# A pooling mixer whose memory parts are split during the product before it, with squares summed on TensorE

## The edit

- While the MLP's last product before the mixer runs, the eight memory chunks are loaded and split into the upper half of `in_hi` and `in_lo`, which is idle then. In the mixer only the products of keys and values are left; two tiles of keys come ahead of the norm's roots. Values leave by ScalarE (`mem_v_a`) and no longer by VectorE.
- The head norms of the keys move behind the mixer, between the tiles of the query product of the cross attention; the attention waits for the values where it uses them.
- Pooled chunks have buffers of their own (`pool_hi`, `pool_lo`), three in place of two for the sums, and sixteen zeros ahead of each row, so that a level of the window sum is one addition with no copy of the first columns.
- The window products stand behind chunks 2, 4, 6 and 7.
- An adder "pe" is new: a chunk's squares are summed over partitions by TensorE straight from the buffer of squares (`sum_part`), accumulated in the bank of the roots. All eight chunks of the norm behind the mixer, the last four of the norm ahead of it, and the last chunk of the six post-norms of the first block use it.

```diff
@@ -228,15 +232,31 @@
             self.square_slot[(r, c)] = (b, self.square_freed[b])
             self.square_freed[b] = self.added(r, c)
 
+    @staticmethod
+    def sum_parts(adders):
+
+        return [max(c for c, a in enumerate(adders) if c == 0 or a != "pe")] + [c for c, a in enumerate(adders) if c and a == "pe"]
+
     def added(self, r, c):
-        return ("added_p" if self.runs[r]["adders"][c] == "pool" else "added_v", (r, c))
-
-    def pre_norm(self, r, gain, x):
-        self.run(r, KD, S, "rstd_tok", "rstd", ["dve"] * KD, gain, x)
+        adder = self.runs[r]["adders"][c]
+        return ("summed", ("sq", r, c)) if adder == "pe" else ("added_p" if adder == "pool" else "added_v", (r, c))
+
+    def sum_part(self, r, group=None):
+
+        run = self.runs[r]
+        if run["begun"] == 0:
+            self.held[self.take(("roots", r), ("rooted", ("roots", r)), group)] = True
+        self.step("sum_part", r, run["begun"])
+        run["begun"] += 1
+
+    def pre_norm(self, r, gain, x, adders=["dve"] * KD):
+        self.run(r, KD, S, "rstd_tok", "rstd", adders, gain, x)
         self.norm_of[x] = r
 
     def roots(self, r, group=None):
-        self.take(("roots", r), ("rooted", ("roots", r)), group)
+        while self.runs[r]["begun"] < len(self.runs[r]["parts"]):
+            self.sum_part(r, group)
+        self.held[self.bank[("roots", r)]] = False
         self.root_before[r], self.last_root = self.last_root, r
         self.diagonal(r)
         self.step("roots", r)
...
@@ -327,20 +347,27 @@
                 yield
 
     def mem_keys(self, key, which, l, data, banks, first=0, count=KD):
+        yield from self.mem_key_tiles(key, which, l, data, banks, first, count)
+        if which == 1:
+            self.head_freed = [None] * 4
+            yield from self.mem_key_norms(key, which, l, banks)
+
+    def mem_key_tiles(self, key, which, l, data, banks, first=0, count=KD):
         w = ("w_xkv", "xa_w_kv_2")[which]
         p = Product((key, "keys"), w, l, KD, chunk_columns(P * first, count), key, data, "mem_k", MEM, group=2, made=which, half=first)
         for _ in self.product(p, banks):
             yield
-        if which == 1:
-            self.head_freed = [None] * 4
-            for h in range(0, X_HEADS, 2):
-                heads = [[2 * i, 2 * i + 1] for i in (h, h + 1)]
-                yield from self.head_norm(HeadNorm((key, "norm", h), (key, "keys"), "kT", heads, MEM, ("xa_k_norm_g_2", 2 * l), 1.0,
-                                                   "mem_now"), banks)
-
-    def mem_values(self, key, which, l, half, data, banks):
+
+    def mem_key_norms(self, key, which, l, banks):
+        for h in range(0, X_HEADS, 2):
+            heads = [[2 * i, 2 * i + 1] for i in (h, h + 1)]
+            yield from self.head_norm(HeadNorm((key, "norm", h), (key, "keys"), "kT", heads, MEM, ("xa_k_norm_g_2", 2 * l), 1.0,
+                                               "mem_now"), banks)
+            yield
+
+    def mem_values(self, key, which, l, half, data, banks, leave="mem_v"):
         w = ("w_xkv", "xa_w_kv_2")[which]
-        p = Product((key, "values", half), w, l, KD, ((D + MIX * half, MIX),), key, data, "mem_v", blocks=MB, made=which,
+        p = Product((key, "values", half), w, l, KD, ((D + MIX * half, MIX),), key, data, leave, blocks=MB, made=which,
                     half=half)
         for _ in self.product(p, banks):
             yield
...
@@ -490,7 +517,7 @@
 
     s.phase()
     post, key = ("post", 1, l, "mix"), ("mem", 0, l, 1)
-    s.run(post, KD, S, "rstd_tok", "rstd", ["dve"] * KD)
+    s.run(post, KD, S, "rstd_tok", "rstd", ["dve"] * (KD - 1) + ["pe"])
     out = Product(("w_out", l), "w_out", l, KD, chunk_columns(0, KD), turn, "in", "wide", gain=("g_mix_post", KD * l), post=post)
     s.run_product(out, None, s.mem_parts(key, 0, ("g_x_mem", KD * l), "mem"))
...
@@ -529,19 +556,24 @@
         norms = {m: HeadNorm((q.key, m), q.key, "qT", [[m - 3, m - 2], [m - 1, m]], S, ("xa_q_norm_g_2", 2 * l), X_D ** -0.5, "head_sq")
                  for m in (3, 7)}
         after, followers = s.with_head_norms(q, norm, norms)
-        s.run_product(q, norm, after=after)
+        key_norms, s.later = s.later, None
+        s.run_product(q, norm, key_norms, after=after)
+        for _ in key_norms or ():
+            pass
         s.drain(followers)
         ready = ("left_v", (norms[7].key, KD - 1))
     units = [dict(t=t, h=h, col=X_HEADS * t + h, turn=X_HEADS * t + h, first=True, finish=True, width=MEM)
              for t in range(TB) for h in range(X_HEADS)]
     a = Attend(("cross_a", which, l), "cross", units, 2, ready, l, which)
+    if which and l:
+        a.values = [("left_a", ((("mem", 1, l), "values", half), MB - 1)) for half in range(2)]
     s.attend(a)
     turn = ("cross_o", which, l)
     s.turn_tokens(turn, range(KD), ("left_v", (a.key, "finish", len(units) - 1)))
     new, n = ("x", 1 + which, l, "cross"), ("pre", 1 + which, l, "ffn")
     if which == 0:
         post = ("post", 1, l, "cross")
-        s.run(post, KD, S, "rstd_tok", "rstd", ["dve"] * KD)
+        s.run(post, KD, S, "rstd_tok", "rstd", ["dve"] * (KD - 1) + ["pe"])
         out = Product(("xo", which, l), w_o, l, KD, chunk_columns(0, KD), turn, "in", "wide", gain=(post_gain, KD * l), post=post)
         key, which, layer, gain = next_memory(l, 0)
         s.run_product(out, None, s.mem_parts(key, which, gain, "cross"))
...
@@ -563,7 +595,7 @@
                     after=s.last_tile() if half else None)
         s.run_product(p, None if half else norm)
         if half:
-            s.run(post, KD, S, "rstd_tok", "rstd", ["pool"] * (KD - 3) + ["dve"] * 3)
+            s.run(post, KD, S, "rstd_tok", "rstd", ["pool"] * (KD - 3) + ["dve"] * 2 + ["pe"])
         p = Product(("ffn_out", l, half), "w_ffn_out", l, n, chunk_columns(0, KD), made, "h", "ffn_out" if half else "ffn_first",
                     k0=a0, gain=("g_ffn_post", KD * l), post=post)
...
@@ -596,11 +628,13 @@
                     x_old=x, x_new=new)
         x = new
         if half and next_n:
-            s.pre_norm(next_n, None, new)
+            s.pre_norm(next_n, None, new, ["dve"] * 4 + ["pe"] * 4)
+            beside = s.mem_parts(("mem", 1, 1), 1, ("mem_norm_g_2", 0), "upper", after)
             last = {t: [(m, 1) for m in range(4)] for t, tile in enumerate(p.tiles) if tile["last"]}
             for tile, part in s.product(p, cut=last):
                 if p.tiles[tile]["last"]:
                     s.step("chunk", next_n, part[0], after)
+                next(beside, None)
         else:
             s.run_product(p)
     return next_n, x
...
@@ -608,23 +642,28 @@
 
 def pool_mixer(s, l, norm, x):
     s.phase()
+    s.step("pool_zeros")
     key = ("mem", 1, l)
-    memory = iter(s.mem_job(key, 1, l, ("mem_norm_g_2", 0), "mem", 0, None))
+    memory = chain(s.mem_key_tiles(key, 1, l, "upper", None),
+                   *(s.mem_values(key, 1, l, half, "upper", None, "mem_v_a") for half in range(2)))
+    next(memory)
+    next(memory)
     s.roots(norm)
-    next(memory, None)
-    next(memory, None)
+    next(memory)
     s.rows(norm)
     new, n = ("x", 2, l, "mix"), ("pre", 2, l, "x")
-    s.pre_norm(n, ("xattn_norm_g_2", KD * l), new)
+    s.pre_norm(n, ("xattn_norm_g_2", KD * l), new, ["pe"] * KD)
     src = ("pooled", l)
 
     def window(g):
-        p = Product(("window", g), "od_pool_w_2", 0, 2, chunk_columns(0, 2), src, "in", "window", k0=2 * g, src0=2 * g,
+        p = Product(("window", g), "od_pool_w_2", 0, 2, chunk_columns(0, 2), src, "pooled", "window", k0=2 * g, src0=2 * g,
                     gain=("od_scale_2", 2 * g), x_old=x, x_new=new, half=2 * g)
         for tile, part in s.product(p, cut={0: [(0, 1), (1, 1)]}):
             if part[0]:
                 for c in (2 * g, 2 * g + 1):
                     s.step("chunk", n, c, s.last_tile())
+        for c in (2 * g - 2, 2 * g - 1) if g else ():
+            s.sum_part(n)
 
     def sums(c):
         s.step("pool_h", l, norm, x, c)
@@ -632,30 +671,24 @@
         while width < POOL_WINDOWS[c // 2]:
             s.step("pool_sum", c, width)
             width *= 2
-            if width <= 4:
-                next(memory, None)
-
-    after = s.last_tile()
+
     sums(0)
     for c in range(KD):
+        if c + 1 < KD:
+            sums(c + 1)
+        next(memory, None)
         if c:
             s.step("pool_lo", src, c - 1)
-        if c + 1 < KD:
-            sums(c + 1)
-        s.step("pool_out", src, c, after)
+        next(memory, None)
+        s.step("pool_out", src, c)
         if c == KD - 1:
             s.step("pool_lo", src, c)
-        next(memory, None)
-        next(memory, None)
-        if c >= 5:
+        if c == KD - 2:
             for _ in memory:
                 pass
-            for g in {5: (0, 1), 6: (2,), 7: (3,)}[c]:
-                window(g)
-        if c == 5:
-            memory = s.mem_values(key, 1, l, 0, "mem", None)
```

(98 more changed lines are left out.)

## The computation

```python
POOL_WINDOWS = (2, 4, 8, 16)

def rms_norm(x, g):
    xf = x.astype(jnp.float32)
    y = xf * lax.rsqrt(jnp.mean(xf * xf, axis=-1, keepdims=True) + EPS)
    return (y * g.astype(jnp.float32)).astype(x.dtype)

def pool_mixer(h, pool_w, scale):
    B, S, D = h.shape
    hf = h.astype(jnp.float32)
    cs = jnp.pad(jnp.cumsum(hf, axis=1), ((0, 0), (1, 0), (0, 0)))
    t = jnp.arange(S)
    diffs = []
    for g, w in enumerate(POOL_WINDOWS):
        sl = slice(g * POOL_GROUP_DIM, (g + 1) * POOL_GROUP_DIM)
        lo = jnp.maximum(t + 1 - w, 0)
        window_sum = cs[:, 1:, sl] - cs[:, lo, sl]
        count = jnp.minimum(t + 1, w).astype(jnp.float32)[None, :, None]
        diffs.append(window_sum / count - hf[..., sl])
    d = jnp.stack(diffs, axis=2)
    out = jnp.einsum('bsgc,gcd->bsgd', d, pool_w.astype(jnp.float32)).reshape(B, S, D)
    return (out * scale.astype(jnp.float32)).astype(h.dtype)

def memory_xattn(h, mem_n, w_q, w_kv, q_g, k_g, w_o):
    B, S, D = h.shape
    M = mem_n.shape[1]
    q = rms_norm((h @ w_q).reshape(B, S, XA_HEADS, XA_HEAD_DIM), q_g)
    k, v = jnp.split(mem_n @ w_kv, 2, axis=-1)
    k = rms_norm(k.reshape(B, M, XA_HEADS, XA_HEAD_DIM), k_g)
    v = v.reshape(B, M, XA_HEADS, XA_HEAD_DIM)
    s = jnp.einsum('bshc,bmhc->bhsm', q, k).astype(jnp.float32) * (XA_HEAD_DIM ** -0.5)
    p = jax.nn.softmax(s, axis=-1)
    o = jnp.einsum('bhsm,bmhc->bshc', p, v.astype(jnp.float32)).astype(h.dtype)
    return o.reshape(B, S, D) @ w_o

def sq_relu_mlp(h, w1, w2):
    return jnp.square(jax.nn.relu(h @ w1)) @ w2

def second_block(x, mem, ...):
    mem_n = rms_norm(mem, mem_norm_g)
    for l in range(DEPTH):
        h = rms_norm(x, mix_norm_g[l])
        if l % 2 == 0:
            ...
        else:
            o = l // 2
            x = x + pool_mixer(h, od_pool_w[o], od_scale[o])
        x = x + memory_xattn(rms_norm(x, xattn_norm_g[l]), mem_n, xa_w_q[l], xa_w_kv[l],
                             xa_q_norm_g[l], xa_k_norm_g[l], xa_w_o[l])
        x = x + sq_relu_mlp(rms_norm(x, mlp_norm_g[l]), mlp_w1[l], mlp_w2[l])
    return x

def reference(...):
    x = first_block(...)
    return second_block(x, ...)
```

## The kernel as it stood

| | |
|---|---|
| time, median of 3 | 3164.16 us (3160.49 to 3167.53) |
| profiled execution, its own time | 3161.43 us |
| span of the profile | 3160.1 us |
| TensorE matmul busy | 2981.1 us, 94% |
| TensorE weight load busy | 2430.5 us, 77% |
| VectorE busy | 1651.4 us, 52% |
| ScalarE busy | 1263.5 us, 40% |
| GpSimd busy | 33.3 us, 1% |
| granted clock of TensorE, mean | 0.967 |
| chain that ended last | TensorE 79%, VectorE 11%, ScalarE 5%, issue 3%, DMA 2% |

### Profiler output for the unedited kernel

One profiled execution on the slowest core, in us unless ns is written; L12 is line 12 of the kernel. 1 busy time (PEld: TensorE's weight loads), 2 busy tenths in 40 slices (PEclk: granted clock), 3 DMA queues, 4 the chain that ended last, 5 costly groups with the idle time before them and its releaser, 6 DMA issues.

```text
span 3160.1 us, 35506 instructions
## 1 busy us (share of the span) xinstructions
PE 2981.1 (94%) x14000; PEld 2430.5 (77%) x14000; DVE 1651.4 (52%) x2887; ACT 1263.5 (40%) x2100; POOL 33.3 (1%) x42
## 2 busy tenths in 40 slices
PE   7989999999989899999999898999999977999999
PEld 6767777888866778778888676878888866788887
DVE  6654555534456555565344577555434366544342
ACT  4564434333335554443233454434423223333241
POOL 0000000000000000000000000000000001000000
PEclk8989999999998999999999999999999988999999
DMA  3102313333321113133333222212232323123322
GB/s 135 41 28 82 102 54 105 99 113 93 111 87 42 42 41 100 54 94 106 100 93 114 87 94 68 84 63 70 91 100 87 107 87 100 29 94 98 100 94 80
DMA packets 82965, 266.18 MB, mean 84 GB/s; under 512 B 9456, under 2 KB 20080, under 8 KB 82160
## 3 DMA queue, kind: packets, MB, share of 16 engines
q1 hardware_dynamic: 82080, 262.44, 26.5%
q10 hardware_dynamic: 720, 1.48, 0.1%
HBM read 261.79 MB, written 2.10 MB: 84 GB/s over the span
## 4 chain that ended last, share of the span: by engine, by line
PE 79%; DVE 11%; ACT 5%; issue 3%; DMA 2%; POOL 0%; DVEq 0%; ACTq 0%; SPq 0%
PE bank L1068 21%; PE bank L1069 21%; PE bank L1071 21%; PE bank L1199 4%; PE bank L1183 4%; PE bank L1190 2%; DVE w_lo L1542 2%; PE bank L1063 2%; PE bank L1065 1%; PE bank L1064 1%; PE bank L1106 1%; PE bank L1092 1%; DVE sq_sum L1553 1%; ACT w_hi L1226 1%; DVE in_lo L1573 1%
## 5 line engine op out<-in xcount | busy, mean ns | idle before, releaser
L1542 DVE TENSOR_TENSOR w_lo<-stage,w_hi 128x1024 fp32r<-128x1024 f32 (+2 forms) x480 | 572.2, 1200 | 922.4 <-ACT w_hi L1226 922.2
L1068 PE MATMUL bank<-in_hi,w_hi 128*128 128x512 f32 (+1 forms) x2368 | 927.5, 392 | 26.3 <-DVE w_lo L1542 21.4
L1071 PE MATMUL bank<-in_lo,w_hi 128*128 128x512 f32 (+1 forms) x2368 | 914.5, 386 | 19.9 <-DVE in_lo L1573 14.1
L1069 PE MATMUL bank<-in_hi,w_lo 128*128 128x512 f32 (+1 forms) x2368 | 912.5, 385 | 0.0
L1226 ACT ACTIVATE w_hi<-stage 128x1024 fp32r<-128x1024 f32 (+2 forms) x480 | 492.0, 1034 | 920.3 <-PE bank L1071 853.4
L1068 PEld LDWEIGHTS bank<-in_hi,w_hi 128*128 128x128 f32 x2368 | 451.8, 191 | 121.5 <-DVE w_lo L1542 23.5
L1071 PEld LDWEIGHTS bank<-in_lo,w_hi 128*128 128x128 f32 x2368 | 450.1, 190 | 116.1 <-DVE in_lo L1573 21.5
L1069 PEld LDWEIGHTS bank<-in_hi,w_lo 128*128 128x128 f32 x2368 | 451.5, 191 | 89.6 <-issue 3.9
L1068 PE MATMUL bank<-h_hi,w_hi 128*128 128x512 f32 x864 | 336.4, 389 | 0.0
L1071 PE MATMUL bank<-h_lo,w_hi 128*128 128x512 f32 x864 | 336.1, 389 | 0.0
L1069 PE MATMUL bank<-h_hi,w_lo 128*128 128x512 f32 x864 | 336.1, 389 | 0.0
(11 more groups left out here) (271 smaller groups left out, 3105.4 us busy)
## 6 DMA issues: line engine op xcount, KB each, us to landing
stage<-weights_dram SPq DMA_DIRECT2D x446, 512.0 KB, 3.6
mem_stage<-memT_dram SPq DMA_DIRECT2D x80, 128.0 KB, 3.1
stage<-weights_dram SPq DMA_DIRECT2D x16, 256.0 KB, 2.6
stage<-weights_dram SPq DMA_DIRECT2D x10, 384.0 KB, 3.0
stage<-weights_dram SPq DMA_DIRECT2D x8, 416.0 KB, 3.1
xT<-xT_dram SPq DMA_DIRECT2D x4, 512.0 KB, 7.3
mem_now<-memT_dram SPq DMA_DIRECT2D x2, 1024.0 KB, 5.9
outT_dram<-xT SPq DMA_DIRECT2D x2, 1024.0 KB, 5.2
```

The costliest lines, as they stand in the source:

```text
L1068: pe.engine.matmul(out, hi[:, j, cols], src_hi[:, p.src0 + c, 0:p.width], start=first, stop=False)
L1069: pe.engine.matmul(out, lo[:, j, cols], src_hi[:, p.src0 + c, 0:p.width], start=False, stop=False)
L1071: mm = pe.engine.matmul(out, hi[:, j, cols], src_lo[:, p.src0 + c, 0:p.width], start=False, stop=last)
L1542: dve.engine.tensor_tensor(t.w_lo[:, r, 0:n], t.stage[:, s, 0:n], t.w_hi[:, r, 0:n].bitcast(F32), ALU.subtract).then_inc(dve.up(sig.w_lo, ...
```

## Expected

The stretch from MLP to query product was taken as bound by VectorE and chains between engines, not products. 33 us less there, 5 back, 4 elsewhere gave 32 us less: 3132 us, from 3116 to 3150.

## On the chip

The edit saved 0.51% of the run time.

The changed kernel took 3149.7 us (3145.8 to 3151.6), against 3165.0 us of the kernel before in the same runs: a ratio of 0.9949, 95% interval 0.9933 to 0.9965. That is 15 us less, about half of what was forecast.

What follows compares the result with a forecast made beforehand.

Steps and rivals of the forecast that it cites:

- 33 less, 5 back: MLP's end to query product: 33 us less; key norms reappearing under the query product: about 5 us back.
- 4 us on the post-norms: Six norms elsewhere: a dependent addition of 0.70 us each replaced by four small products, perhaps 4 us less together.
- the stretch from the MLP's end to the query product: Last MLP product before the pooling mixer to the cross attention's query product: about 82 us instead of 115.
- VectorE's work: In the stretch from MLP to query product: VectorE, busy 88.2 us, loses an estimated 21 us, leaving 67.
- the busy share of 0.8 to 0.85: VectorE in that stretch: somewhat busier than before, since memory products wait for no load and pooled chunks have three buffers.
- The key norms under the query product: Query product of the cross attention, TensorE's: sums and spreads of the key norms cost about 5 us there.
- The way to the other side: TensorE waits for VectorE at early windows and sums of squares, blocking memory products; key norms load the query product: 3175 us.
- about ten more sums of squares: TensorE in the mixer stretch: some ten more sums, 0.8 us each at full clock; near 70 us total still fits.

## Afterwards

### Why half of the predicted gain came, and from where

**Main cause.** The 15 us are mainly the work of one small line outside the mixer, which runs twice: the last square of the two post-norms behind the feed-forward products is summed by TensorE and no longer added by VectorE. With the mixer rebuilt and all six post-norms put back the kernel took 3159.3 us (0.9988 of before, 0.9978 to 0.9998), with only these two changed 3147.2 us (0.9942, 0.9926 to 0.9958). The rebuilt pooling mixer is worth about 4 us by itself, because what it gained was given back in the query product behind it. The prediction put 28 us on the mixer with the key norms (33 less, 5 back) and 4 us on the post-norms; measured were about 4 and about 12. That the time still came out at the upper edge of the stated range is luck: two sizes were missed in opposite directions.

**The mixer: the direction right, the size off by 10 us.** The prediction put the stretch from the MLP's end to the query product, 114.7 us before, at 82 us; it took 92.1. VectorE's work was forecast well, at 67 us, and was 68.2. The step that failed is the busy share of 0.8 to 0.85 for the whole stretch: it was 0.74, no higher than before (0.77). It holds for the pooled chunks alone:

```profile
2558.00:2625.00 67.00, 52.04 (x282) 43.23 (x280) 55.67 (x84) 28.15 (x41) 15.13 (x10) 0.91 0.34 114
```

VectorE (third engine) was busy 55.7 of these 67 us, a share of 0.83; before, the pooled chunks took 88 us. Ahead of them stand 17.8 us (12.0 before) and behind them 7, half idle on VectorE. Two waits of the kernel after, of VectorE for the high parts of weights that ScalarE makes and of ScalarE for room to write squares (us in total, times, longest):

```profile
DVE w_lo L1593 <- ACT w_hi L1272: 15.0, 8, 6.9
ACT squares L1291 <- PE bank L1142: 7.5, 3, 6.5
```

And VectorE's wait before:

```profile
DVE w_lo L1542 <- ACT w_hi L1226: 11.1, 11, 1.7
```

There are two buffers of squares, and with the new adder one comes free only when TensorE has summed it. TensorE's sums stood behind two tiles of keys and were themselves 40 records of one-column matmuls (6.0 us). So ScalarE stood 6.5 us for a buffer, its next high part came behind that, and VectorE stood 6.9 us for the high part. With the squares added on VectorE again its longest wait there was 1.6 us, and it was busy 71 of 89.3 us, a share of 0.80; with the sums moved ahead of the key tiles the mixer took 88.6 us. Neither changed the time of the kernel, and the same mixer took 90.5 to 92.1 us in other executions, so this explains 1 to 3.5 of the 10 us. That VectorE's work sets the length was too simple as well: with about 3 us more of it, the additions, the mixer was no longer. What sets the 67 us, beyond the alternation of VectorE and ScalarE, stays open.

**The key norms under the query product: 5 us forecast, 15 measured.** This step lost most of the gain. The prediction counted the sums and spreads of the keys' head norms as matmuls that are added to a full TensorE. But each key norm is a chain, TensorE to ScalarE to VectorE and back to TensorE, and TensorE takes its queue in order. In the query stretch, from the first query matmul to the first scores of the cross attention, it stopped at spreads (5.2 us in sum, 1.7 without key norms) and at a sum (1.9 us), and behind two of these stops it ran at about half clock (the first window holds two of the stops at spreads, the second starts with the sum; PEclk is the third column from the end):

```profile
2654.00:2661.00 7.00, 6.24 (x13) 3.94 (x13) 4.32 (x12) 0.99 (x2) 0.00 (x0) 0.51 0.11 28
2674.00:2681.00 7.00, 6.63 (x20) 5.57 (x21) 4.42 (x11) 2.17 (x4) 0.00 (x0) 0.55 0.31 92
```

The granted clock of the whole stretch was 0.84, against 0.94 before, and the stretch grew from 60.7 to 79.5 us. Without the key norms it took 63.1 us, at 0.92, and the kernel 3134.3 us, 15 us under the change. Some 3 us of the stretch are not the key norms': its first 5 us ran at a clock of 0.50, left from the mixer's end, and with the sums of squares moved ahead of the key tiles, where it began at 1.00, it took 76.1 us. The sum closes with the three corrected terms: 32 us forecast, less 10 in the mixer, less 10 for the key norms, plus 3 to 8 for the post-norms, are 15 to 20 us; measured were 15. The way to the other side that the prediction named, a TensorE that waits in its queue at the early windows and at the sums of squares, and a loaded query product, was right in its second half alone, and far from strong enough to make the kernel slower. In the mixer TensorE's waits fell from 34.5 to 15.0 us: 9.0 of these were for VectorE's part of pooled chunks, none at a sum of squares.

**Putting the key norms back is no way out.** In the mixer they cost about 12 us there and take 13 to 17 from the query stretch; the time was 3149.3 us, no different from the change.

**The post-norms: 4 us forecast for six, about 7 (traces) to 12 (times) measured for two.** The prediction priced the removed addition at its own 0.7 us. What it removed was the place in VectorE's queue: behind the feed-forward products the last addition stood behind two weight splits, and VectorE stood idle for 3.5 us ahead of them, with the square ready. TensorE waited 2.7 us for the addition, and the next twelve matmuls ran at a clock of 0.59 (0.43 us for most of them, and not 0.23). From the start of the 24 matmuls ahead of the sums to the spread this was 13.6 us before and 10.0 after, twice in the program. At three of the other four post-norms TensorE waited only 0.4 us before; the four more products cost about as much, and the same stretch was 9.7 to 9.9 us before and 10.0 to 10.2 after. At the fourth it waited 1.1 us, and the stretch went from 8.0 to 7.5 us. Whether an addition placed ahead of the two splits in VectorE's queue would have brought as much was not tried. On the clock the Trainium skill, "TensorE: Matmul & The Clock Gate", section "What's actually happening", says that the throttled state is the default and activity releases it; the trace agrees here (1.00 ahead of the wait, 0.59 behind it).

**The extra sums of one column do fit, and bring nothing.** The prediction let TensorE take about ten more sums of squares. With these squares back on VectorE the kernel took 3146.4 us (0.9941, 0.9927 to 0.9955), no different from the change.

### What to carry to other kernels

Price an instruction that another engine waits for by its place in its engine's queue, not by its own duration: here 0.7 us of addition behind two weight splits cost 3.6 us, most of it wait and half clock. Work that is a chain between engines is not free where TensorE is full: here it added 5.4 us of stops, and behind two of them the matmuls ran at about half clock. When an engine takes over a sum, it also takes over the moment at which the source buffer comes free; here that held ScalarE for 6.5 us. Before a stretch is rebuilt, price the stretch behind it with the work that moves there.

### What the hardware showed that was not expected

The granted clock fell while TensorE worked through one-column matmuls with no idle time. Windows of the kernel after around the sums of squares ahead of the mixer (from 2545.8 to 2551.9 us only one-column matmuls; PEclk is the third column from the end):

```profile
2541.00:2546.00 5.00, 5.00 (x45) 5.00 (x43) 2.19 (x4) 0.27 (x1) 0.00 (x0) 1.00 0.00 0
2546.00:2549.00 3.00, 3.00 (x26) 3.00 (x26) 0.00 (x0) 0.93 (x2) 0.00 (x0) 0.89 0.00 0
2549.00:2552.00 3.00, 3.00 (x16) 3.00 (x15) 1.70 (x2) 2.22 (x3) 0.31 (x4) 0.50 0.00 0
2552.00:2556.00 4.00, 4.00 (x23) 4.00 (x23) 3.52 (x9) 1.21 (x2) 0.00 (x0) 0.60 0.77 261
```

TensorE is busy all the time, and the clock falls from 2.4 to 1.2 GHz within the sums and stays there into the products of keys. In the kernel with the rebuilt mixer and only the two feed-forward post-norms changed the same sums ran at 1.00 and the clock fell just behind them:

```profile
2545.00:2549.00 4.00, 4.00 (x38) 4.00 (x37) 0.00 (x0) 2.16 (x4) 0.31 (x4) 1.00 0.00 0
2549.00:2553.00 4.00, 4.00 (x23) 4.00 (x24) 3.78 (x8) 2.09 (x4) 0.00 (x0) 0.60 0.40 100
```

Single executions differ ahead of everything that sets them apart: four kernels with the same program up to the MLP's end (the change, the one without key norms, the one with them back in the mixer, the one with the sums ahead of the key tiles) reached it at 2540.2, 2543.6, 2547.2 and 2544.7 us. One place where they part lies in the first block's attention, where the change does nothing: the kernel before waited 2.60 us for a copy, the kernel after 1.17 us for the same one; behind it the one ran at clock 0.50 and the other at 1.00, and 2.3 us more were lost. A difference of 5 us between two traces can therefore be chance; the repeated times decide.
